# Decay differences from three bf16 parts on TensorE, the skip term on GpSimd, and a new order of steps

**Trace summary.** How to read it: one execution, slowest core, us unless ns; L and a number is a source line. 1 busy time by engine, 2 the same in 40 slices (tenths; PEclk the granted TensorE clock), 3 DMA queues, 4 the chain that set the end, 5 groups by cost and what they waited for, 6 DMA issues and landing times.

```text
span 684.9 us, 14794 instructions; the slowest of 8 cores (681.8 to 684.9 us)
## 1 busy us (share of the span) xinstructions
PE 572.7 (84%) x4764; PEld 420.1 (61%) x4764; DVE 434.6 (63%) x913; ACT 360.2 (53%) x731; POOL 146.1 (21%) x229
## 2 busy tenths in 40 slices
PE   1658867989989997999899989997999789658883
PEld 1445644668667866786578658865886578237421
DVE  3374544576767677667675767586667766787232
ACT  2667355653765476547554764567355546431120
POOL 5121002412210221123012301230121122234211
PEclk9977988999999999999999999999999899958997
DMA  8997993300130013001300220005011312543001
GB/s 235 338 268 199 163 170 81 100 1 2 62 124 1 2 62 124 3 1 63 124 2 1 92 95 2 1 33 155 1 32 61 112 32 74 147 133 106 17 32 42
DMA packets 16327, 56.39 MB, mean 82 GB/s; under 512 B 4566, under 2 KB 5369, under 8 KB 13820
## 3 DMA queue, kind: packets, MB, share of 16 engines
q1 hardware_dynamic: 12332, 38.57, 18.3%
q0 software_dynamic: 3776, 16.84, 10.5%
q10 hardware_dynamic: 144, 0.04, 0.1%
HBM read 50.63 MB, written 13.35 MB: 93 GB/s over the span
## 4 chain that ended last, share of the span: by engine, by line
PE 57%; DVE 17%; issue 12%; ACT 8%; DMA 2%; POOL 2%; DVEq 1%; SPq 1%; ACTq 0%; POOLq 0%
PE pb L776 15%; PE pb L563 11%; PE pb L799 8%; PE pb L788 8%; PE pb L664 3%; PE pb L640 3%; DVE xsT L1282 2%; DMA wbrg<-w_units 2%; DVE xnT L1279 2%; ACT L992 2%; DVE cacc L1282 2%; PE pb L826 2%; PE pb L922 1%; DVE xr L1282 1%; DVE y L1282 1%
## 5 line engine op out<-in xcount | busy, mean ns | idle before, releaser
L563 PE MATMUL pb<-xnT,w_in_bf 128*128 128x256 bf16 (+1 forms) x1216 | 165.2, 290 | 27.1 <-DVE xnT L1279 11.9
L563 PEld LDWEIGHTS pb<-xnT,w_in_bf 128*128 128x128 bf16 (+1 forms) x1216 | 119.5, 103 | 60.1 <-issue 34.8
L776 PE MATMUL pb<-xnT,w_in_bf 128*128 128x256 bf16 x1024 | 126.1, 278 | 2.2 <-DVE tmp L1517 2.1
L776 PEld LDWEIGHTS pb<-xnT,w_in_bf 128*128 128x128 bf16 x1024 | 100.7, 100 | 18.4 <-issue 4.0
L1694 POOL TENSOR_TENSOR mrgT<-tg 128x256 bf16<-128x256 f32 x64 | 51.1, 798 | 187.4 <-DVE tg L1282 185.3
L992 ACT ACTIVATE th<-pb 128x512 f32<-128x512 f32 x64 | 38.0, 594 | 88.7 <-PE pb L776 88.6
L1282 DVE SCALAR_TENSOR_TENSOR tg<-th,pb 128x512 f32<-128x512 f32 x64 | 43.8, 685 | 55.0 <-PE pb L788 43.1
L799 PE MATMUL pb<-wout,mrgT 128*128 128x512 bf16 x256 | 59.6, 387 | 0.5 <-POOL mrgT L1694 0.5
L1282 DVE SCALAR_TENSOR_TENSOR xsT<-xbc_raw,par,xsT 128x256 f32<-128x256 f32 x96 | 52.4, 545 | 7.6 <-ACT xsT L992 0.5
L992 ACT ACT_TABLE_LOAD x35 | 44.9, 1283 | 10.6 <-DMA xt<-xp 6.6
L1288 DVE TENSOR_SCALAR pb<-pb,ccol 128x128 f32<-128x128 f32 x128 | 34.7, 352 | 14.7 <-ACT rs L992 14.5
(11 more groups left out here) (236 smaller groups left out, 945.5 us busy)
## 6 DMA issues: line engine op xcount, KB each, us to landing
xt<-xp SPq DMA_DIRECT2D x16, 512.0 KB, 4.0
xr<-xp SPq DMA_DIRECT2D x16, 512.0 KB, 3.7
yp<-xr POOLq DMA_DIRECT2D x16, 512.0 KB, 3.0
wout<-w_units SPq DMA_DIRECT2D x4, 1024.0 KB, 13.6
w_in_bf<-w_in POOLq DMA_DIRECT2D x4, 1024.0 KB, 23.2
w_in_bf<-w_units SPq DMA_DIRECT2D x3, 1024.0 KB, 20.9
wbrg<-w_units SPq DMA_DIRECT2D x2, 1024.0 KB, 17.8
wbrs<-w_units SPq DMA_DIRECT2D x2, 1024.0 KB, 21.1
```

Of the source, the lines that this page charges most:

```text
L563: ins = eng.matmul(bank[b][0:m, 0:SC], lhsT=w_cols(name, kc, c0, m), rhs=xnT[s % 3][:, kc, :], start=kc == 0, stop=kc == 7)
L776: ins = eng.matmul(bv[:, j, :], lhsT=w_cols(gate, kc, (m % 4) * 128, 128), rhs=xnT[s % 3][:, kc, :], start=kc == 0, stop=kc == 7)
```

**Starting point.**

| what | value |
|---|---|
| time, median of 3 (lowest to highest) | 687.07 us (686.36 to 688.23) |
| the profiled execution's own time | 686.46 us |
| its span, slowest core (all cores) | 684.9 us (681.8 to 684.9) |
| TensorE busy, share of the span | 572.7 us, 84% |
| VectorE busy | 434.6 us, 63% |
| ScalarE busy | 360.2 us, 53% |
| GpSimd busy | 146.1 us, 21% |
| chain that ended last | PE 57%, DVE 17%, issue 12%, ACT 8% |

**Reference program.**

```
la = dt * A                                             # (B, L, 8 heads)
cum = cumsum(la, axis=1)                                # inside a chunk
decay = exp(where(mask, cum[:, :, None] - cum[:, None, :], -inf))
scores = einsum('bihn,bjhn->bijh', C, B) * decay
y = einsum('bijh,bjhp->bihp', scores, x * dt) + einsum('bihn,bhpn->bihp', C * exp(cum), h)
h_new = exp(cum_last) * h + einsum('bjhp,bjhn->bhpn', x * dt * exp(cum_last - cum), B)
y = y + d_skip * x                                      # the skip term
```

**Patch.**

- The log decays are repeated 16 times along the columns (`la16`), and one f32 product per step of 128 tokens gives the cumulated sums with heads on the partitions (`cumT`). VectorE splits them into a bf16 part and two bf16 remainders on three groups of partitions (`split`). These three run once per block, in the second half of the block before.
- `bcu` now forms the whole masked difference in PSUM: four selector products spread the sums over the rows, one product with the negated selector subtracts the column, and one product with the identity adds -1e30 above the diagonal. `dec` is the exponential of that, for all heads of a group as before. `ccol` and `diff` are gone.
- A product of its own (`ebc`, four matmuls) feeds `ecum`, which is now one ScalarE operation over 128 partitions instead of two over 64.
- GpSimd multiplies x by the skip factor in place, at the place of the step `at` and once x has been transposed (`dx`); `y1` is one VectorE addition instead of four fused operations.
- The order of the steps in the two halves of a block, the prologue and the epilogue is written out anew.

```diff
 def first_slot(s):
...
-    out = [("cum", *c), ("bcu", *c, 0), ("bcu", *c, 1)]
-    if p >= 0:
-        out += [("xres", p)]
-    out += at7(("zld",), ("zldS", 2), ("zc",), ("zQ", 0), ("zQ", 1))
-    out += [("ccol", *c)]
-    out += nx(("softplus", n), ("dtexp", n), ("la", n), ("scan", n))
+    out = [("ebc", s, 0), ("bcu", s, 0, 0), ("bcu", s, 0, 1)]
+    out += pv(("xres", p))
+    out += at0(("zalrT",))
+    out += nx(("la", n))
...
+    out += [("ecum", s, 0), ("dec", s, 0, 0), ("dec", s, 0, 1)]
+    out += nx(("softplus", n), ("dtexp", n), ("scan", n))
...
 def second_slot(s):
...
-    out = [("cum", *c), ("bcu", *c, 0), ("bcu", *c, 1), ("ccol", *c)] + rms + norm
+    out = [("ebc", s, 1), ("bcu", s, 1, 0), ("bcu", s, 1, 1), ("orms", s, 0), ("ecum", s, 1), ("dec", s, 1, 0), ("dec", s, 1, 1), ("yrms", s, 0),
+           ("og", s, 0), ("yg", s, 0)]
...
-    out += [("sc", *c), ("xtok", *c), ("scm", *c), ("xdt", *c)]
-    out += pv(("fsq", p, 0), ("wo", p, 1), ("res", p, 1))
-    out += norm_a[2:3]
-    out += [("at", *c), ("atm", *c)]
-    out += at7(("zg3",), ("zog",), ("zH", 0), ("zxb", 2))
-    out += norm_a[3:]
-    out += norm_b[:2]
-    out += nx(("x", n, 4), ("xraw", n, 4), ("x", n, 5), ("xraw", n, 5))
-    out += [("mul", *c), ("o", *c), ("osq", *c), ("t1", *c)]
+    out += [("sc", s, 1), ("xtok", s, 1), ("scm", s, 1), ("xdt", s, 1)]
+    out += pv(("fsq", p, 0), ("wo", p, 1))
+    out += [("at", s, 1)]
+    out += n2(("xnT", t, 0))
+    out += [("mul", s, 1)]
+    out += pv(("res", p, 1))
+    out += at7(("zxb", 2))
+    out += [("atm", s, 1)]
+    out += at7(("zog",), ("zg3",))
+    out += n2(("xnTg", t, 0), ("xsq", t, 1), ("xn", t, 1))
+    out += nx(("x", n, 4))
+    out += pv(("fin", p, 0))
+    out += nx(("xraw", n, 4))
+    out += [("o", s, 1), ("osq", s, 1)]
+    out += nx(("x", n, 5), ("xraw", n, 5), ("g", n, 0))
+    out += [("t1", s, 1)]
+    out += pv(("fsq", p, 1))
+    out += nx(("la16", n), ("cumT", n))
+    out += at7(("zH", 1))
+    out += nx(("split", n), ("gsil", n, 0), ("g", n, 1), ("gsil", n, 1))
...
-            def cum_step(s, ci):
+            def cumT_step(s):
+
+                b = SHORT[("cumT", s)]
+                claim(b, ("csplit", 4 * s + 4))
+                q.wait_ge("la16_ok", s + 1)
+                for ci in range(2):
+                    ins = eng.matmul(bank[b][:, ci * 128:(ci + 1) * 128], lhsT=la16[:, ci, :],
+                                     rhs=tri_f[:, :], start=True, stop=True)
+                ins.then_inc(S["cumT_ps"], 1)
+
+            def ebc_step(s, ci):
+
                 c = 2 * s + ci
-                b = SHORT[("cum", s, ci)]
-                claim(b, ("ccol_ok", c + 1))
-                q.wait_ge("la_ok", s + 1)
-                eng.matmul(bank[b][:, 0:8], lhsT=tri_f[:, :], rhs=latok[s % 2][:, ci, :], start=True, stop=True).then_inc(S["cum_ps"], 1)
+                b = SHORT[("ebc", s, ci)]
+                claim(b, ("ecum_ok", c + 1))
+                q.wait_ge("c_sel", 6)
+                q.wait_ge("csplit", 4 * s + 4)
+                for hh in range(4):
+                    ins = eng.matmul(bank[b][:, hh * 128:(hh + 1) * 128], lhsT=sel2[:, hh, :], rhs=cum3[:, ci * 128:(ci + 1) * 128], start=True, stop=True)
+                ins.then_inc(S["ebc_ps"], 1)
 
             def bcu_step(s, ci, g):
-                c = 2 * s + ci
+
+                c, po = 2 * s + ci, bank[B_BCU[g]]
+                cols = cum3[:, ci * 128:(ci + 1) * 128]
                 claim(B_BCU[g], ("dec_ok", 2 * c + g + 1))
+                q.wait_ge("c_sel", 6)
+                q.wait_ge("csplit", 4 * s + 4)
                 for hh in range(4):
                     h = 4 * g + hh
-                    ins = eng.matmul(bank[B_BCU[g]][:, hh * 128:(hh + 1) * 128], lhsT=latok[s % 2][:, ci, h:h + 1].broadcast_to([128, 128]),
-                                     rhs=tri_f[:, :], start=True, stop=True)
-                ins.then_inc(S["bcu_ps"], 1)
+                    eng.matmul(po[:, hh * 128:(hh + 1) * 128], lhsT=sel[:, 0, h:h + 1].broadcast_to([128, 128]), rhs=cols,
+                               start=hh == 0, stop=False, skip_group_check=True)
+                eng.matmul(po[:, :], lhsT=cols, rhs=sel[:, 1, 4 * g:4 * g + 4].unsqueeze(2).broadcast_to([128, 4, 128]), start=False, stop=False,
+                           skip_group_check=True)
+                eng.matmul(po[:, :], lhsT=ident_bf[:, :], rhs=below[:, :].unsqueeze(1).broadcast_to([128, 4, 128]), start=False, stop=True,
+                           skip_group_check=True).then_inc(S["bcu_ps"], 1)
...
-            def ecum_step(s, ci, g):
-                c, pr = 2 * s + ci, slice(64 * g, 64 * g + 64)
-                q.wait_ge("bcu_ps", 2 * c + g + 1)
+            def ecum_step(s, ci):
+                c = 2 * s + ci
+                q.wait_ge("ebc_ps", c + 1)
                 q.wait_ge("h_ok", 2 * c - 1)
-                act(expcum[pr, :, :], v4(bank[B_BCU[g]][:, :], 4)[pr, :, :], AF.Exp, "ecum_ok")
+                q.wait_ge("cs_ok", c)
+                act(expcum[:, :, :], v4(bank[SHORT[("ebc", s, ci)]][:, :], 4), AF.Exp, "ecum_ok")
 
             def dec_step(s, ci, g):
                 c = 2 * s + ci
-                q.wait_ge("diff_ok", 8 * c + 4 * g + 4)
+                q.wait_ge("bcu_ps", 2 * c + g + 1)
+                q.wait_ge("mg_ok", 2 * c - 2 + g + 1)
                 q.wait_ge("xw_ok", c)
                 act(decay[:, 4 * g:4 * g + 4, :], v4(bank[B_BCU[g]][:, :], 4), AF.Exp, "dec_ok")
...
+            def la16_step(s):
+                q.wait_ge("la_ok", s + 1)
+                q.wait_ge("cumT_ps", s)
+                eng.tensor_copy(out=la16[:, :, :].rearrange("p c (k h) -> p c k h", k=16), in_=latok[s % 2][:, :, :].unsqueeze(2).broadcast_to([128, 2, 16, 8])).then_inc(S["la16_ok"], 1)
+
+            def split(s):
+
+                r = bank[SHORT[("cumT", s)]][:, 0:SC]
+                q.wait_ge("cumT_ps", s + 1)
+                q.wait_ge("bcu_ps", 4 * s)
+                q.wait_ge("ebc_ps", 2 * s)
+                eng.tensor_copy(out=cum3[:, :], in_=r).then_inc(S["csplit"], 1)
+                q.wait_ge("csplit", 4 * s + 1)
+                tt(r[64:128, :], r[64:128, :], cum3[64:128, :], ALU.subtract, "csplit")
+                q.wait_ge("csplit", 4 * s + 2)
+                eng.tensor_copy(out=cum3[64:128, :], in_=r[64:128, :]).then_inc(S["csplit"], 1)
+                q.wait_ge("csplit", 4 * s + 3)
+                tt(cum3[96:128, :], r[96:128, :], cum3[96:128, :], ALU.subtract, "csplit")
...
-            def ccol_step(s, ci):
-                c = 2 * s + ci
-                q.wait_ge("cum_ps", c + 1)
-                q.wait_ge("diff_ok", 8 * c)
-                ts(ccol[:, :], bank[SHORT[("cum", s, ci)]][:, 0:8], -1.0, None, ALU.mult, None, "ccol_ok")
-
-            def diff_step(s, ci, g):
-                c = 2 * s + ci
-                q.wait_ge("ccol_ok", c + 1)
-                q.wait_ge("ecum_ok", 2 * c + g + 1)
-                for hh in range(4):
-                    d = bank[B_BCU[g]][:, hh * 128:(hh + 1) * 128]
-                    ts(d, d, ccol[:, 4 * g + hh:4 * g + hh + 1], 0.0, ALU.add, ALU.min, "diff_ok")
...
             def y1_step(s, ci):
                 c, sl = 2 * s + ci, slice(ci * 128, (ci + 1) * 128)
-                q.wait_ge("par", 16)
                 q.wait_ge("y_ps", c + 1)
                 q.wait_ge("yg_ok", c)
                 q.wait_ge("ysq_ok", c)
-                for cc in range(4):
-                    stt(y1[:, cc, :], xsT[s % 2][:, cc, sl], dskc[:, cc:cc + 1], bank[B_Y[cc // 2]][:, (cc % 2) * 128:(cc % 2 + 1) * 128],
-                        ALU.mult, ALU.add, "y1_ok")
+                q.wait_ge("dx_ok", c + 1)
+                tt(y1[:, :, :].rearrange("p (b cc) i -> p b cc i", b=2), pair(B_Y, 256).rearrange("p b (cc i) -> p b cc i", cc=2),
+                   xsT[s % 2][:, :, sl].rearrange("p (b cc) i -> p b cc i", b=2), ALU.add, "y1_ok")
...
+            def dx_step(s, ci):
+
+                c, xc = 2 * s + ci, xsT[s % 2][:, :, ci * 128:(ci + 1) * 128]
+                q.wait_ge("par", 16)
+                q.wait_ge("xtok_ps", c + 1)
+                eng.tensor_tensor(out=xc, in0=xc, in1=dskc.unsqueeze(2).broadcast_to([128, 4, 128]), op=ALU.mult).then_inc(S["dx_ok"], 1)
```

More of the change, by code:

```diff
@@ L103, in v4 @@
     return ap.rearrange("p (h i) -> p h i", h=h)
[L106 to L112, removed]
-def prologue():
[L116 to L131, removed]
@@ L134, in last_norm @@
[L134 to L145, removed]
+def prologue():
+    return [("xsq", 0, 0), ("xn", 0, 0), ("xsq", 0, 1), ("xnTg", 0, 0), ("xn", 0, 1), ("zsq",), ("xnT", 0, 0), ("xnT", 0, 1), ("xnTg", 0, 1), ("wcast", 0),
+            ("wcast", 2), ("rates", 0), ("zxn",), ("alr", 0), ("dt", 0), ("wa", 0), ("softplus", 0), ("dtexp", 0), ("la", 0), ("scan", 0), ("la16", 0),
+            ("cumT", 0), ("split", 0), ("x", 0, 0), ("wcast", 1), ("zxnT",), ("xraw", 0, 0), ("eb", 0), ("ktT", 0, 0), ("xraw", 0, 1), ("ebl", 0),
```

(171 more changed lines are left out.)

89 lines of the change are left out of this document (20 added, 69 removed).

**After the run.** New time over old: 0.9921, so faster.

| what | before | after |
|---|---|---|
| time, median | 687.32 us | 682.42 us |
| ratio to before (95% interval) | | 0.9921 (0.9895 to 0.9947) |
| span of the profiled execution, slowest core | 684.9 us | 679.2 us |
| TensorE busy | 572.7 us | 563.8 us |
| VectorE busy | 434.6 us | 406.9 us |

Faster by 0.8%, about 5 us. Executions in which the cores of a die were disturbed are left out of all ratios here, and of the 679.8 us of the first experiment; the other medians hold them, and can stand some 0.5 us above their ratio.

A forecast was written before the change was run, and what follows sets the result against it. The prediction took TensorE to bound the middle of the kernel; 10 us from shorter waits in eight blocks and 3 us from less TensorE work made 13 us, so 674 us, with a range of 661 to 688 us.

The forecast's parts named there:

- TensorE bounds the middle, with at most 4.0 us of idle time per block to win: Between 318 and 387 us TensorE works 65.0 of 69.0 us; shorter waits can win some 30 us in eight blocks.
- TensorE's own work hardly shrinks: Per 128-token step, cheaper products replace 2.03 us of f32 broadcasts, leaving about 0.17 us less, 3 us in sixteen steps.
- The 3 us of the sum: TensorE's smaller work over sixteen 128-token steps, about 0.17 us each, added to 10 us of shorter waits.
- VectorE is left with 0.9 to 1.7 us less per step: Per 128-token step VectorE loses subtractions, clamps and part of its skip term, and gains five operations per block.
- the 1.6 us of the estimate: GpSimd's new product, twice as wide as its 0.798 us merge, was estimated at 1.6 us, with room on GpSimd.
- If a third of the idle 4.0 us goes, that is 1.3 us per block: In the middle blocks TensorE's waits shrink by a third of its idle time, 10 us in eight blocks.
- The new order lets TensorE wait for the split or GpSimd's product, 1.5 us more per block: Strongest opposing case: TensorE waits in each block for the serial split or GpSimd's product, ending at 696 us; slower 0.16.
- the rival: The opposing case: TensorE waits about 1.5 us more per block for split or GpSimd's product, 696 us; slower 0.16.

The follow-up runs named there:

- the first experiment: The kernel before with only the epilogue's list of steps taken from the changed kernel, all computation as before: 679.8 us, ratio 0.9891.

**Why the prediction was wrong: the gain came from the epilogue, and the steady blocks grew.**

The prediction gave 674 us, in a range of 661 to 688, as a gain of 13 us from cheaper TensorE work and shorter waits in the steady blocks. The time is 682.4 us: the range holds it and the direction is right, but the gain is 5 us, and it came from elsewhere. That range and direction hold is luck, for the blocks that were to win became longer.

**The main cause of the measured outcome.** With only the epilogue's new list of steps put into the kernel before, everything else as it was, the kernel took 679.8 us against 687.3 (ratio 0.9891, 0.9870 to 0.9912), and the part of the span from the last block's first gates product to the end fell from 77.0 to 69.7 us, exactly as in the changed kernel. Part of that is shorter waits of TensorE, part its clock, whose mean in that part rose from 0.83 or 0.86 before (by core) to 0.89 on all eight. The rest of the change won nothing on balance: on core 1 it lost 3.4 us at the start and 0.75 us in each of five steady blocks, and won 3.8 us in the two intervals ahead of the epilogue. The prediction never looked at the epilogue, though the diff rewrites it.

**"TensorE bounds the middle, with at most 4.0 us of idle time per block to win": right as a bound, but none of it was won.** TensorE's idle time per steady block (core 1, mean of five) was 4.35 us before, 5.70 in the changed kernel, and about 5.0 in the two kernels whose blocks became shorter (66.4 and 65.9 us against 67.4). Those are shorter because TensorE was busy for less, 61.4 and 60.9 us against 63.0.

**"TensorE's own work hardly shrinks", 0.17 us per step: right, a little short.** From the start of the decay's products to the start of the next other product, a step took 2.0 to 2.1 us before, the eight-column product included. Now the seven groups of `ebc` and `bcu` take 1.54 us (0.22 us each), and the f32 product of the cumulated sums 0.44 to 0.52 us per block. That is some 0.3 us less per step and 0.6 us per block, as in TensorE's busy time at the same clock of 0.97 (63.0 us of a block before, 62.4 in the changed kernel). The 3 us of the sum were there, but longer waits took them back. Where TensorE's busy time fell by more than that, in the shorter blocks, it ran at a higher clock (1.00).

**"VectorE is left with 0.9 to 1.7 us less per step": right, a little short.** By the operations it lost 2.17 us of clamps, 0.16 us for the column (161 ns each) and 0.44 us of the skip term, and gained 2.0 us per block for the split and its input: 1.8 us per step. GpSimd's product took 1.05 us, not the 1.6 us of the estimate.

**"If a third of the idle 4.0 us goes, that is 1.3 us per block": the step that failed.** The idle time did not go, it rose to 5.70 us per block. The prediction saw that the path to the decay became shorter, which is true, but the decay had not been on the path that TensorE waited for: its two exponentials had come behind the norms, and TensorE was idle for 0.0 us ahead of the products that use the decay (180 to 600 us). Freed of VectorE, they were put at the front of the block in the new order, and ScalarE works through its queue in order. So 1.08 us of work that TensorE was not yet waiting for stood ahead of the gate decays and of the norms, for which TensorE's next products needed their banks. With those two exponentials moved behind the norms, and nothing else, the kernel took 671.9 us (ratio 0.9766, 0.9747 to 0.9786), and the steady block 65.9 us in place of 68.1: about 1.0 us of that is the shorter wait, and 1.2 us is TensorE's clock, which stayed at 1.00 behind it. Giving v another bank instead left the time at 684.3 us: the next product then waited for the same queue.

The Trainium skill, TensorE: Matmul & The Clock Gate (the table at its head), calls the queues of ScalarE, VectorE and GpSimd strictly first in, first out; the trace agrees, with the gate decays' exponential starting at 272.27 us, as the two decay exponentials (from 271.31 us, 1.08 us) end, though the product that it reads had ended at 268.7 us.

**The new operations were worth something, but less than forecast.** With them in the kernel before's order, placed so that no queue waits for another's backlog, the kernel took 682.9 us (0.9942, 0.9925 to 0.9958): the steady block 66.4 us, 1.0 less than before, the last interval ahead of the epilogue 3.5 us less, the start 6.3 us more (core 1). In that run the epilogue had its old order. The 1.0 us is not the idle time that the forecast meant: two of the five blocks, at the clock of the kernel before (0.97), took 67.3 and 67.4 us, as long as before, and three, at 1.00, took 65.8. That the new steps lengthen the start was not in the sum. How much each of them adds there was not tried. In the changed kernel's start the wait of the f32 product for its input alone is 4.1 us, but waits of the start are not simply added.

**"The new order lets TensorE wait for the split or GpSimd's product, 1.5 us more per block": half right.** The new order did lengthen the block, by 0.75 us. The longest of TensorE's new waits, 2.57 us per block, was for ScalarE's queue, which the rival does not name. The next, 1.4 us per block ahead of the h product (the update of the SSD state), was for VectorE with the split in its queue, as the rival has it, and was there in the best run too. With the split moved later that wait fell to 0.5 us, but the kernel became slower (694.0 us), because the f32 product then waited up to 2.4 us for its input; what the split costs where it stands stays open. GpSimd's product shows as no wait of TensorE.

**How much an order can cost.** The same new operations with four steps placed without regard to the other queues took 714.7 us: one product waited up to 3.7 us per block for an input behind VectorE's backlog, another 2.3 us for a bank that ScalarE was late to read. Between that and the run with the places mended lie 32 us, many times what the operations are worth.

**What to carry to other kernels.**

Where engines run in-order queues, an operation whose input comes early is not for that reason to be issued early: ask what stands behind it in the same queue, and who waits for that. When a change rewrites the order of the whole program, cut the span at points that both kernels share before looking for causes, and try each part of the list by itself: here a list of steps that had nothing to do with the new arithmetic brought as much as the whole gain. Compare blocks at the same granted clock as well: here a kernel whose mean block was 1.0 us shorter had blocks as long as before wherever the clock was as before. A wait that a new buffer takes away tells nothing of its cause until the time falls with it.
